# Differential attention of a two-layer DeltaNet/attention block: units of one head and one query block, one combination pass, token-major outputs

### Which function is being tuned?

```python
def attend(qb, keys, vals):
    s = jnp.einsum('bqhmd,bkhmd->bhmqk', qb, keys).astype(jnp.float32)
    p = jax.nn.softmax(s, axis=-1)
    p = (p[:, :, 0] - lambda_full * p[:, :, 1]).astype(vals.dtype)
    return jnp.einsum('bhqk,bkhe->bqhe', p, vals)

def finish(o):
    bsz, t = o.shape[:2]
    y = rms_norm(o, subln) * (1.0 - lambda_init)
    return y.reshape(bsz, t, DA_V_WIDTH) @ w_out
```

### What was edited?

- **Q rows**: ScalarE no longer copies q; VectorE's first rotary pass reads the bank and multiplies by 1/8 (the factor for the swapped copy is in ScalarE's copy), and its last pass writes the two halves of `qz`, now kept for all heads, in two instructions of 64 partitions. The row's bank is released by the first of these. GpSimd zeroes the other halves of `qz` once, after MLP 0.
- **V rows**: a row goes to a buffer of two, `vst`, and is transposed right after the next row's products into `vn`, now kept for all heads.
- **Attention**: the hardware loops over heads are gone; each engine's order is written out over 32 units u = 4h + t. The maximum is negated as it is taken. The exponentials of both maps are combined in one pass, pc = e0 + (-lambda * l0/l1) * e1, without division by the sums. ScalarE instead of VectorE copies the transposed block to `pT` (128x512 and 128x256). The output is six products of 128 columns for each unit, `pT` stationary, `vn` moving: token-major, four units to a bank, banks 6 and 7 in turn.
- **Head norm**: along the free dimension, since the output is token-major and its factor 1/l0 cancels in the norm but for the epsilon. ScalarE squares (128x512), VectorE sums by block of 128 and adds eps * l0^2, GpSimd raises the 128x4 result to -0.5, VectorE multiplies (128x512), TensorE transposes back in four pieces, ScalarE and VectorE write the high and low halves `yhl` of the output projection's operand. These steps stand between those of the next head's units.

```diff
-        qT = at("qT", [P, HEADS, LAT], where=region_q)
-        vT = at("vT", [P, HEADS, TOK], where=region_q + 40960)
+        qz = at("qz", [P, HEADS, 2, LAT], where=region_q - 8192)
+        yhl = at("yhl", [P, HEADS, 2, LAT], F32R, where=region_q - 8192)
+        vn = at("vn", [P, HEADS, NT, P], where=region_q + 49152)
+        vst = at("vst", [P, 2, TOK], where=region_s)
...
+            pool.wait_ge(proj_done, S_QKV)
+            pool.wait_ge(ada_done, 96)
+            pool.memset(qz[64:P, :, 0, :], 0.0)
+            pool.memset(qz[0:64, :, 1, :], 0.0).then_inc(qz_zero, 1)
...
+            for h in range(HEADS):
+                pool.wait_ge(o_z, h + 1)
+                pool.tensor_tensor(oms[:, 2, 4 * h:4 * h + 4], oms[:, 1, 4 * h:4 * h + 4], oms[:, 3, 0:4], ALU.pow).then_inc(o_rs, 1)
...
+            def softmax_exp(u, m):
+
+                act.wait_ge(mx_ready, 2 * u + m + 1)
+                if u >= 2:
+                    act.wait_ge(pc_ready, u - 1)
...
+            def probs_out(u):
+
+                act.wait_ge(pt_ps, u + 1)
+                if u >= 2:
+                    act.wait_ge(at_ps, u - 1)
...
+            for u in range(4 * HEADS):
+                if u + 1 < 4 * HEADS:
+                    softmax_exp(u + 1, 0)
+                if u >= 6 and u % 4 == 2:
+                    head_high(u // 4 - 1)
+                probs_out(u)
+                if u >= 4 and u % 4 == 0:
+                    head_square(u // 4 - 1)
+                if u + 1 < 4 * HEADS:
+                    softmax_exp(u + 1, 1)
...
+            def combine(u):
+
+                dve.wait_ge(e_ready, 2 * u + 2)
+                dve.reciprocal(lrec[:, u:u + 1], lsum[:, 1, u:u + 1]).then_inc(rl_ready, 1)
+                dve.wait_ge(rl_ready, u + 1)
+                dve.scalar_tensor_tensor(lcf[:, u:u + 1], lsum[:, 0, u:u + 1], sc32[:, 3, 5:6], lrec[:, u:u + 1],
+                                         op0=ALU.mult, op1=ALU.mult).then_inc(cf_ready, 1)
+                dve.wait_ge(cf_ready, u + 1)
+                if u >= 2:
+                    dve.wait_ge(pt_ps, u - 1)
+                dve.scalar_tensor_tensor(pc[:, u % 2, :], pr[:, u % 2, 1, :], lcf[:, u:u + 1], pr[:, u % 2, 0, :],
+                                         op0=ALU.mult, op1=ALU.add).then_inc(pc_ready, 1)
...
+            for u in range(4 * HEADS):
+                if u + 1 < 4 * HEADS:
+                    row_max(u + 1, 0)
+                combine(u)
+                if u + 1 < 4 * HEADS:
+                    row_max(u + 1, 1)
+                if u >= 4 and u % 4 == 0:
+                    head_mean(u // 4 - 1)
+                if u >= 5 and u % 4 == 1:
+                    head_scale(u // 4 - 1)
+                if u >= 6 and u % 4 == 2:
+                    head_low(u // 4 - 1)
...
+            for u in range(4 * HEADS):
+                if u + 1 < 4 * HEADS:
+                    scores(u + 1, 0)
+                if u:
+                    weighted(u - 1)
+                if u >= 6 and u % 4 == 2:
+                    head_t(u // 4 - 1)
+                if u + 1 < 4 * HEADS:
+                    scores(u + 1, 1)
+                probs_t(u)
+            weighted(4 * HEADS - 1)
+            head_t(HEADS - 1)
...
+                for k in range(KC):
+                    if u == 0:
+                        pe.wait_ge(yl_ready, k + 1)
```

More of the change, by code:

```diff
@@ L665, in qkvs @@
                         act.activation(row(kT, o - 8)[:, LATS], lat[:, :], ACT.Copy)
[L666 to L672 removed]
+                    if o >= 2:
+                        act.wait_ge(rp_sin, 8 if o == 8 else o - 1)
@@ L724, in _ @@
+            head_square(HEADS - 1)
+            head_high(HEADS - 1)
             for u in range(8):
@@ L1106, in _ @@
+            head_mean(HEADS - 1)
+            head_scale(HEADS - 1)
+            head_low(HEADS - 1)
             for u in range(8):
@@ L1381, in _, with scores @@
-            attend(0, first=True)
-            with pe.Fori(1, HEADS) as h:
-                attend(h)
-            for u in range(8):
-                matmul3(u, hh, hl, GROUPS[:1], S_DAOUT + u, None if u else y_lo, 8)
+                    if 4 * b + u >= 17:
+                        values(4 * b + u - 17)
+            values(7)
+            def scores(u, m):
+                if u:
+                    pe.wait_ge(e_ready, 2 * u + m - 1)
+                h, t = u // 4, u % 4
+                for i in range(2):
+                    ins = pe.matmul(sps[m][:, i, 0:384], qz[:, h, m, t * P:(t + 1) * P], kT[:, h, 384 * i:384 * (i + 1)], start=True, stop=True)
+                ins.then_inc(s_ps, 1)
@@ new lines, in probs_t, with weighted @@
+            def probs_t(u):
+                pe.wait_ge(pc_ready, u + 1)
+                if u:
+                    pe.wait_ge(pT_ready, u)
+                for c in range(NT):
+                    ins = pe.transpose(pb[c // 4][:, (c % 4) * P:(c % 4 + 1) * P], pc[:, u % 2, c * P:(c + 1) * P], ident)
+                ins.then_inc(pt_ps, 1)
+            def weighted(u):
+                h, t = u // 4, u % 4
+                pe.wait_ge(pT_ready, u + 1)
+                if t == 0 and h >= 2:
+                    pe.wait_ge(yl_ready, h - 1)
+                for c in range(NT):
+                    ins = pe.matmul(pb[6 + h % 2][:, t * P:(t + 1) * P], pT[:, u % 2, c, :], vn[:, h, c, :], start=(c == 0), stop=(c == NT - 1))
+                ins.then_inc(at_ps, 1)
@@ new lines, in _ @@
+            weighted(4 * HEADS - 1)
+            head_t(HEADS - 1)
+            for u in range(8):
+                pe.wait_ge(lo_done, S_DAOUT + u + 1)
+                pe.wait_ge(drained, S_DAOUT + u - 1)
+                for k in range(KC):
+                    if u == 0:
+                        pe.wait_ge(yl_ready, k + 1)
+                    for j, (w, i) in enumerate(((whi, 0), (whi, 1), (wlo, 0))):
+                        ins = pe.matmul(pb[2 * (u % 2)][:, :], w[u % 2][:, k, :], yhl[:, k, i, :], start=(k == 0 and j == 0), stop=(k == KC - 1 and j == 2))
+                ins.then_inc(proj_done, 1)
```

243 lines of the change are left out of this document (108 added, 135 removed).

### What did one profiled run look like?

How to read it: one execution, slowest core, us unless ns; L and a number is a source line. 1 busy time by engine, 2 the same in 40 slices (tenths; PEclk the granted TensorE clock), 3 DMA queues, 4 the chain that set the end, 5 groups by cost and what they waited for, 6 DMA issues and landing times. The chain is left out here.

```text
span 2999.1 us, 37863 instructions
## 1 busy us (share of the span) xinstructions
PE 2640.2 (88%) x14953; PEld 2215.5 (74%) x14953; DVE 1280.0 (43%) x2101; ACT 892.8 (30%) x1453; POOL 127.8 (4%) x124
## 2 busy tenths in 40 slices
PE   7799996999999996989999999979955555899998
PEld 7688895888888894768888888858722322688886
DVE  0255523676766663432232222243153444444443
ACT  1232222322223316242121212165223233433322
POOL 0000002221121110000000000000000000000000
PEclk6599998999999997899999999979988888999999
DMA  6023341000000010213232323212100000133321
GB/s 184 22 85 97 106 126 47 1 1 2 1 2 1 1 71 1 71 36 117 73 92 85 113 85 106 71 54 67 57 0 0 0 0 0 56 99 98 98 94 60
DMA packets 209301, 170.96 MB, mean 57 GB/s; under 512 B 4857, under 2 KB 205963, under 8 KB 209163
## 3 DMA queue, kind: packets, MB, share of 16 engines
q1 hardware_dynamic: 208523, 165.85, 17.7%
q0 software_dynamic: 640, 3.15, 0.4%
HBM read 163.73 MB, written 5.24 MB: 56 GB/s over the span
## 5 line engine op out<-in xcount | busy, mean ns | idle before, releaser
L1129 PE MATMUL bank<-hh,whi 128*128 128x512 f32 (+1 forms) x1792 | 533.4, 362 | 67.3 <-DVE hl L763 30.0
L1129 PE MATMUL bank<-hh,wlo 128*128 128x512 f32 (+1 forms) x1792 | 522.8, 356 | 0.0
L1129 PE MATMUL bank<-hl,whi 128*128 128x512 f32 (+1 forms) x1792 | 522.5, 356 | 0.0
L1129 PEld LDWEIGHTS bank<-hh,whi 128*128 128x128 f32 x1792 | 294.4, 192 | 132.4 <-issue 52.3
L451 ACT ACTIVATE whi<-raw 128x1024 fp32r<-128x1024 f32 x200 | 211.0, 1055 | 464.7 <-PE bank L1129 464.1
L1129 PEld LDWEIGHTS bank<-hh,wlo 128*128 128x128 f32 x1792 | 295.4, 192 | 48.8
L1129 PEld LDWEIGHTS bank<-hl,whi 128*128 128x128 f32 x1792 | 295.2, 192 | 47.9
L744 DVE TENSOR_TENSOR wlo<-raw,whi 128x1024 fp32r<-128x1024 f32 x200 | 244.7, 1223 | 125.8 <-ACT whi L451 125.3
L996 DVE SCALAR_TENSOR_TENSOR xT<-bank,mods,xT 128x512 f32<-128x512 f32 x120 | 75.8, 659 | 389.4 <-PE bank L1129 389.4
L1129 PE MATMUL bank<-hidh,wlo 128*128 128x512 f32 (+1 forms) x768 | 233.6, 358 | 0.0
L1129 PE MATMUL bank<-hidh,whi 128*128 128x512 f32 (+1 forms) x768 | 233.1, 358 | 0.0
(11 more groups left out here) (212 smaller groups left out, 3246.5 us busy)
## 6 DMA issues: line engine op xcount, KB each, us to landing
raw<-in_mlp_w SPq DMA_DIRECT2D x64, 1024.0 KB, 5.4
adaw<-in_ada_w SPq DMA_DIRECT2D x96, 512.0 KB, 4.0
raw<-in_dn_w_in SPq DMA_DIRECT2D x16, 1024.0 KB, 6.5
raw<-in_da_w_qkv SPq DMA_DIRECT2D x12, 1024.0 KB, 5.1
raw<-in_dn_w_out SPq DMA_DIRECT2D x4, 1024.0 KB, 5.0
raw<-in_da_w_out SPq DMA_DIRECT2D x4, 1024.0 KB, 4.9
z_scratch<-zst POOLq DMA_DIRECT2D x8, 384.0 KB, 3.1
zin<-z_scratch SPq DMA_DIRECT2D x1, 3072.0 KB, 16.2
```

The costliest lines, as they stand in the source:

```text
L1129: ins = pe.matmul(pb[2 * (u % 2) + i][:, 0:n], w[u % 2][:, k, :], x[:, k, cols], start=(k == 0 and j == 0), stop=(k == KC - 1 and j == 2))
```

### What were the times without the change?

| | us |
|---|---|
| median of three executions | 3002.33 (3000.45 to 3005.75) |
| profiled execution, its span from first to last instruction | 2999.1 |
| projection of Q, K, V | about 1980 to 2163 |
| attention, eight heads | about 2163 to 2550 |
| output projection, norm, MLP 1, output | about 2551 to 2999 |

### What did the forecast say?

The order of the steps, no engine, was taken to bound the attention stage; it falls from 388.5 to 187.4 us. Span 2999.1 - 201.2 = 2797.9, with 3.2 for the median 2801 us (ratio 0.933), range 2786 to 2850.

### What happened to the run time?

Faster: a run takes 7.2% less time than it did.

The changed kernel takes 2788.97 us (median of four executions, 2784.87 to 2789.71), the kernel before, run beside it, 3002.76 us (2999.1 of span in the profiled execution). The ratio is 0.9284, 95% interval 0.9273 to 0.9296. The profiled execution after has a span of 2787.9 us, so the span fell by 211.2 us. 2801 was forecast, in a range of 2786 to 2850. Each execution listed with its span is 1.8 us longer than it (here 2789.71 and 2787.9); the prediction took 3.2, as it set the span of one execution beside the median of others.

A forecast was written before the change was run, and what follows sets the result against it.

The forecast's parts named there:

- The bound: Attention stage before: the order of the steps, not any engine, bounds it; 388.5 us, 13% of the span.
- The unit: Attention stage after: 4.95 us each, TensorE the bound at 4.89, just above the loop; 31 units take 153.5 us.
- The loop: Attention unit after: transpositions 0.72, scores 1.49, maximum 0.99, coefficient 0.47, combination 1.08; 4.75 us in all.
- the spread's lower end: Forecast time's own spread, 2787 to 2831 us, from units of 4.75 to 5.6 and edges of 1 to 3 us.
- v's transpositions in the rows: V rows: transpositions of v at 0.72 us each, unhidden as TensorE has no gap; 5.0 us added for seven.
- Q rows: Q rows of the projection: between -0.5 and +2 us for the eight rows, taken as 0.
- The edges: Seven head edges: 1.15 us for square and mean, 0.35 for back transpositions; 7 x 1.5 = 10.5 us.
- The zeroings: GpSimd's two after MLP 0: 4.7 to 8.3 us each, at most 17, covered by 40 us.
- The first power: GpSimd, head norm: 1.0 us, some 4 us of cover; a skill-based estimate made the sum 2 us longer.
- hook into each other: Attention units: in-order engines wait for the wrong one, units 5.6 to 6.6 us, 20 to 51 us more; 17%.
- The slow power: Head scaling: power of X us costs each head X - 4; from 29 us the whole gain is lost; 2%.
- Rival 1: Attention stage: clock falls to 1.2 GHz, TensorE's unit some 9.2 us, 132 us more, 2933 us; 6%.

The follow-up runs named there:

- reordering alone: Kernel before with only VectorE's order changed to maximum of map 0, combination of the block before, maximum of map 1: 2970.31 us.
- one pass fewer in the path: Kernel before with the combination in one pass, leaving out map 0's division by its sum: 2985.53 us.
- The later norm: Changed kernel with the head's mean, scaling, high and low parts and back transpositions written one unit later: 2780.71 us, ratio 0.9257.
- half the output products: Changed kernel with three of the six output products of each unit left out: 2785.27 us.
- the long power: Changed kernel with GpSimd making each head's power eight times in a row, each waiting for the one before: 2835.15 us.
- the heads apart: Changed kernel with each head's last unit, norm and back transposition finished before the next head's first scores: 2860.3 us.
- the combination first: Changed kernel with VectorE's combination ahead of both next maxima: 2798.70 us; with half the output products as well, 2800.93 us.

### Why the prediction came out right, point by point

**The bound.** That the order, not an engine, bounded the stage held: reordering alone took 33 us off the kernel before, one pass fewer in the path 18 (some 3 of each are the clock), and the overlap of heads is worth up to 71 in the changed kernel. What is left of the 214 (the copy on ScalarE, output products inside the pipeline, the norm along the free dimension without function table loads) was not tried part by part. A part is the clock, 0.83 in a head before and 1.00 after. As an estimate, the six output products of a head took 8.3 us and would take 5.2 at full clock by the prediction's own working, 25 us for eight heads. No run separates this from the order.

**The unit, the term that was mis-sized.** 4.95 us were taken, 4.60 measured. The loop was predicted at 4.75, with 0.99 from maximum to reciprocal. But 0.99 runs from the maximum's start to the scaling instruction's (2326.81 to 2327.80), and that one needs the maximum's result. The reciprocal doesn't, and starts after 0.87, before the maximum's listed 0.96 are over. TensorE was predicted at 4.89 by adding durations of the timeline (2.75 for two maps, 1.42 for the weight loads of six products). Such durations overlap the next group's: from start to start they are 2.58 and 1.34, and the transpositions 0.68 instead of 0.72. And the 0.05 or more that each was to wait for the other did not come: two loops tied at 4.60 gave 4.60. The measured unit lies below the 4.75 that the prediction gave as its least. And the spread's lower end was added wrongly: units of 4.75 and edges of 1 us take 9.7 off 2801, which is 2791 and not 2787. So the measured 2789 is below what the prediction's own terms allow at their least. The mechanism was right, but that the range starts at 2786 and holds the result is luck.

| | predicted, us | measured, us |
|---|---|---|
| handover after the last V product | 3.0 | 3.7 |
| first scores to first transposition | 7.7 | 7.72 |
| 31 units with seven edges | 153.5 + 10.5 | 152.3 |
| last transposition to first output product | 7.7 | 7.41 |
| sum, without v's transpositions | 182.4 | 171.15 |
| v's transpositions in the rows | 5.0 | 3.8 |
| Q rows | 0 | +0.5 |

The stage is 217.4 us shorter; 3.8 for v, 0.5 for Q and 2.3 ahead of the projection (1.7 of it the norm's 32 products, at a granted clock of 0.72) go against it: 210.8, beside 211.2 of span. The forecast was 12 us too high in time. 2.1 of these come of the 3.2 us added to the span, and 10.0 are the span's. The line of the 31 units alone is 11.7 too high, and the smaller lines and the 2.3 us ahead of the projection offset a part of it.

**The edges.** 1.5 us each was predicted and 1.0 + 0.47 measured, for the reason given: square and mean ahead of the next maximum, back transpositions on TensorE. The later norm shows that the 1.0 was a matter of place.

**The small parts.** The handover is longer since v's last row is transposed behind v's row 6 and its copies, two waits of 1.16 and 1.05 us. Q rows wait 0.3 us more in every second row; +0.5 us in eight is inside the given −0.5 to +2. GpSimd:

```profile
1943.18 3.51 POOL L449 MEMSET qz<- 64x4096 f32 x1 [866.60 <-PE bank L1187]
1946.73 3.50 POOL L450 MEMSET qz<- 64x4096 f32 x1
...
2202.78 1.04 POOL L456 TENSOR_TENSOR oms<-oms 128x4 f32<-128x4 f32 x1 [27.89 <-DVE oms L1131]
```

The zeroings take 3.5 us each, less than the lower bound of 4.7, and end at 1950.2, 36 us before Q row 0's first pass into `qz` begins (1986.57). The first power takes 1.04 us, against 1.0 taken. The later start by 6 us that the Trainium skill ("GPSIMD Engine Reference", 2.1) gives for the first call of a freshly loaded routine does not appear: it began 0.15 us after the mean (a later one 0.08), and the sum without it was right. Whether its code had been loaded before, the trace doesn't show. Its rule to keep elementwise work off GpSimd (4.1 of the same page of the Trainium skill) prices operations with two inputs, so it bears on the power, but not on the zeroings too, as the prediction took it. To break it for the power cost nothing but at the last head, where VectorE waits 1.12 us; what VectorE would have taken for a power no run shows.

**The rivals.** The clock stayed at 1.00 in the units, with half the output products too; where an experiment put waits of several us into every head (the long power, the heads apart) it fell, to a mean of 0.72 to 0.83 in the stretches at the edges. The loops did not hook into each other as written; with the combination first they did, through ScalarE's copy, for 0.44 us a unit near the start. That rival had the right mechanism and the right engine, at less than its price (0.65 us or more), but the order in the change keeps out of it. The slow power costs more than 8 (X - 4) us, which is 37 at 8.6: the cover is 3.0 and the last head has none, and it cost 46, a part of it the clock. Rival 1's 9.2 us for a unit should be 9.7 by its own terms (0.67 more for the transpositions, 4.17 for the rest), 147 more instead of 132; nothing hangs on it.

### What carries over to other kernels?

When a stage is bound by handovers, write out one period as a loop through the engines in their program orders and add it from start to start; do the same for the busiest engine, and take pipelined products from start to start too, as their listed durations overlap. Where the two come out equal, a saving on the engine alone leaves the period as it is (0.6 us of TensorE's work gave nothing in a plain unit); that a saving on the loop alone does the same follows from the sum and was not shown. A short serial piece (here a norm's mean) belongs a period later, where its engine waits anyway: moving it was worth 0.9 us for each head at no cost. And put every pass that one engine makes for another (the copy between two exponentials) into the loop: a reorder that looks harmless on VectorE closed a longer loop through ScalarE.

### What did the runs show of the hardware that was not expected?

- The same eight products of 384 columns took 2.82 us in one kernel and 4.46 in another, behind the same two waits of about 1.1 us, with granted clocks of 1.00 and 0.63 in the stretch. An edit that gains 2 us can lose it by this, and 1.7 us of the 2.3 ahead of the projection are such a difference between two executions (0.72 against 1.00). It hangs on something that these traces don't show.
- A power on GpSimd for 128x4 elements takes 1.01 us in each of eight calls (1.04 in the first), and eight in a row, each waiting for the one before, take 8.6 us.
- GpSimd zeroes 64x4096 fp32 in 3.5 us, 0.86 ns for an element of a partition, where its copy took 881 ns for 772.
- TensorE at 91% of the time, with waits of 0.84 us at the seven edges and 1.14 at the first transposition, kept a granted clock of 1.00 over 168 us.
